# The first two groups' query, key and value products from one load of the slabs, and three stores of kept products moved back

**Profile.** One profiled execution on the slowest core, in us unless ns is written; L12 is line 12 of the kernel. 1 busy time (PEld: TensorE's weight loads), 2 busy tenths in 40 slices (PEclk: granted clock), 3 DMA queues, 4 the chain that ended last, 5 costly groups with the idle time before them and its releaser, 6 DMA issues.

```text
span 2152.8 us, 39548 instructions; the slowest of 8 cores (2131.9 to 2152.8 us)
## 1 busy us (share of the span) xinstructions
PE 2022.6 (94%) x12448; PEld 1008.5 (47%) x12448; DVE 1102.6 (51%) x2167; ACT 970.3 (45%) x2101; POOL 146.9 (7%) x247
## 2 busy tenths in 40 slices
PE   3778999999999999999999999999999999999898
PEld 1334445544555445554455445454455444554443
DVE  4266445563555635556466536555355644455434
ACT  2444354344645455553443345443654436544312
POOL 2000000000000000000000000000000000000000
PEclk8998999999999999999999999999999999999999
DMA  9978759994577632336244633346233543234342
GB/s 206 198 133 217 167 117 188 189 239 158 141 196 187 207 134 93 127 128 216 108 147 154 222 125 110 127 143 211 99 137 129 179 156 124 103 118 148 130 146 116
DMA packets 90192, 332.13 MB, mean 154 GB/s; under 512 B 7480, under 2 KB 47816, under 8 KB 61328
## 3 DMA queue, kind: packets, MB, share of 16 engines
q0 software_dynamic: 70480, 243.62, 41.6%
q1 hardware_dynamic: 19520, 85.98, 11.7%
HBM read 322.32 MB, written 50.33 MB: 173 GB/s over the span
## 4 chain that ended last, share of the span: by engine, by line
PE 77%; DMA 8%; DVE 6%; ACT 5%; issue 5%; ACTq 0%; DVEq 0%; SPq 0%; POOLq 0%
PE pbank L943 20%; PE pbank L935 18%; PE pbank L763 8%; PE pbank L899 5%; PE pbank L801 5%; PE pbank L909 4%; PE pbank L767 3%; PE pbank L927 3%; PE pbank L812 3%; DMA sb_wsl<-w_in 2%; PE pbank L757 2%; DMA sb_wsl<-w_out 2%; DMA wcopy<-sb_VA 1%; DMA sb_wsl<-w_xkv 1%; DMA wcopy<-sb_wsl 1%
## 5 line engine op out<-in xcount | busy, mean ns | idle before, releaser
L1014 ACT ACTIVATE sb_PT<-pbank 128x512 bf16<-128x512 f32 (+3 forms) x640 | 327.9, 532 | 435.8 <-DVE pbank L1191 323.3
L935 PE MATMUL pbank<-sb_hAC,sb_wsl 128*128 128x512 bf16 (+2 forms) x2112 | 455.9, 362 | 4.3 <-DVE sb_hAC L1137 2.1
L943 PE MATMUL pbank<-sb_wsl,sb_big 128*128 128x512 bf16 x1152 | 269.1, 380 | 7.7 <-DVE sb_big L1296 7.6
L935 PEld LDWEIGHTS pbank<-sb_hAC,sb_wsl 128*128 128x128 bf16 x2112 | 187.3, 98 | 186.5 <-issue 23.0
L1284 DVE SCALAR_TENSOR_TENSOR sb_x<-pbank,sb_stat,sb_x 128x512 f32<-128x512 f32 x256 | 191.2, 749 | 162.2 <-PE pbank L943 161.6
L1296 DVE TENSOR_TENSOR sb_big<-sb_rtmp 128x512 bf16<-128x512 bf16 x256 | 108.9, 425 | 318.1 <-ACT sb_rtmp L1082 317.5
L1082 ACT ACTIVATE sb_rtmp<-pbank 128x512 bf16<-128x512 f32 x256 | 152.2, 596 | 193.3 <-PE pbank L935 190.8
L801 PE MATMUL pbank<-sb_QTx,sb_KTx 73*128 73x512 bf16 (+3 forms) x640 | 219.6, 352 | 2.0 <-DVE sb_S_f L1235 0.9
L943 PE MATMUL pbank<-sb_kmT,sb_big 128*128 128x512 bf16 x896 | 207.2, 379 | 0.0
L763 PE MATMUL pbank<-sb_hAC,sb_wsl 128*128 128x512 bf16 x800 | 195.7, 403 | 5.7 <-DMA sb_wsl<-w_in 3.3
L812 PEld LDWEIGHTS pbank<-sb_VA,sb_PT 128*128 128x128 bf16 x2176 | 143.2, 98 | 105.7 <-issue 17.3
(11 more groups left out here) (166 smaller groups left out, 2239.5 us busy)
## 6 DMA issues: line engine op xcount, KB each, us to landing
sb_wsl<-wcopy POOLq DMA_DIRECT2D x146, 1024.0 KB, 5.9
sb_kmT<-wcopy POOLq DMA_DIRECT2D x45, 1024.0 KB, 5.7
wcopy<-sb_wsl SPq DMA_DIRECT2D x19, 1024.0 KB, 9.7
out<-sb_x SPq DMA_DIRECT2D x32, 512.0 KB, 7.1
sb_x<-x SPq DMA_DIRECT2D x28, 512.0 KB, 9.0
sb_xt<-x SPq DMA_DIRECT2D x27, 512.0 KB, 5.9
sb_wsl<-w_up POOLq DMA_DIRECT2D x12, 1024.0 KB, 17.3
sb_kmT<-w_down POOLq DMA_DIRECT2D x8, 1024.0 KB, 15.7
```

The costliest lines, as they stand in the source:

```text
L935: i = e.matmul(bank[:, c0:c1], wk[:, k, cb * 128:(cb + 1) * 128], hAC[:, HC, k, c0:c1], start=k == 0, stop=k == 7)
L943: i = e.matmul(bank[:, :], big[:, k, tsl], wk[:, k, :], start=k == 0, stop=k == 7)
L1014: e.activation(PT[:, j.n % 4, j.c:512], bank[:, j.c:512], AF.Exp).then_inc(S["ex.act"], 1)
```

**Old kernel.**

| | before |
|---|---|
| time, median of 3 runs | 2142.78 us (2142.1 to 2147.8) |
| the profiled execution | 2154.39 us, span of its slowest core 2152.8 us |
| spans of the eight cores | 2131.9 to 2152.8 us |
| PE busy | 2022.6 us (94% of the span) |
| DVE, ACT busy | 51%, 45% |
| store of a first-use slab, 1024 KB | 9.7 us from issue to landing (median) |
| load of four x tiles at the start, 512 KB each | 10.3 us (median) |
| first load of the fourth `w_in` slab issued, after the first slab's store | 31.55 us |

**Computes.**

```python
h = rms_norm(x, norm_mix)
qa, ka, va, qg, kg, vg, glr, rg = split(h @ w_in)          # 1024 -> 3088 columns
o_a = moba_attention(qa, ka, va, rp_table)                 # 8 heads of 64, own block and top 3 past blocks of 256
o_g = rms_norm(gla_chunked(qg, kg, vg, log_a), g_norm) * silu(rg)
x = x + concat[o_a, o_g] @ w_out
kx, vx = split(rms_norm(mem, norm_mem) @ w_xkv)            # 256 memory tokens, 4 heads of 256
x = x + (softmax(rms_norm(x, norm_xattn) @ w_xq @ kx.T / 16) @ vx) @ w_xo
x = x + square(relu(rms_norm(x, norm_mlp) @ w_up)) @ w_down
return rms_norm(x, norm_final)                             # x: 2048 x 1024 for each sequence
```

**Change tried.** Group 1's x tiles are loaded as soon as the third slab of the start has landed, its norms are taken among group 0's v products, and its q, k and v products follow on the same three slabs. The copies of these three slabs to DRAM are issued at group 1's use of them. Group 0's normed input lives in the other half of `hAC`, and the normed memory in a new buffer `hM`; group 1's queries lie in a part of VA not yet used. The three v, q, k slab reads ahead of group 0's `w_out` product fall away. The kept products are staged in the unused half of the keys and in input buffers, each with its own semaphore; three of the stores (`keeplate`) wait until the first `w_out` slab has landed. VA is laid out as 66 elements for each head with the column of ones behind the values.

```diff
+    def project_first_two():
+        n0 = P.n_of("norm2")
+        a = [dict(s=0, g=g) for g in range(2)]
+        w = [P.slab("w_in", 512 * c) for c in range(3)]
+        P.fresh.difference_update(w)
+        for c in range(4):
+            P.add("qp", ..., w=w[0], c=c, xn=n0, **a[0])
+        for c in range(4):
+            P.add("kp", ..., w=w[1], c=c, **a[0])
+        for t in range(4):
+            P.add("vp", ..., w=w[2], t=t, **a[0])
+            norm1("pre", 0, 1, t, ("xt", "px", "h0", "h1")[t])
+            if t:
+                norm2(0, HA, t - 1)
+        norm2(0, HA, 3)
+        n1 = P.n_of("norm2")
+        P.add("memload")
+        P.fresh.update(w)
+        for c in range(4):
+            P.add("qp", ..., w=w[0], c=c, xn=n1, **a[1])
+        for c in range(4):
+            P.add("kp", ..., w=w[1], c=c, **a[1])
+        for t in range(4):
+            P.add("vp", ..., w=w[2], t=t, **a[1])
...
         keys(0)
         project("vx", 1024)
+        project("vx", 1536)
         keys(1)
-        project("vx", 1536)
         values(0)
         values(1)
+        P.add("keeplate")
...
-            steps = project_qkv(i, f.slot if i == 1 else nothing)
-            next(steps)
             if i == 0:
-                P.add("memload")
-            if i >= 2:
-                last_fin(i - 2)
-            next(steps)
-            if i == 1:
+                project_first_two()
+            elif i == 1:
                 P.totals[0] = f.end()
-                P.add("ones")
-                P.ring = [3] + P.ring
-            for _ in steps:
-                pass
+                heads_across()
+                P.ring = P.ring + [3]
+            else:
+                if i == 2:
+                    P.add("ones", at=P.n_of("qk"))
+                for n, _ in enumerate(project_qkv(i, nothing)):
+                    if n == 0:
+                        last_fin(i - 2)
...
-        keep_vw = {(0, 0): keep_AB[:, 0], (0, 1): keep_AB[:, 1], (1, 0): kmT[:, :, :], (1, 1): keep_AB[:, 0]}
+        keep_wk = {(0, 0): KTx[:, 2], (0, 1): KTx[:, 3], (1, 0): hAC[:, HC], (1, 1): hM[:, :, :]}
+        keep_vw = {(0, 0): KTx[:, 2], (0, 1): KTx[:, 3], (1, 0): kmT[:, :, :], (1, 1): hAC[:, HC]}
...
                 elif j.kind == "wk" and j.n % 2 == 0:
-                    if j.n == 16:
-                        e.wait_ge(S["keepA"], 16)
-                        e.wait_ge(S["keepB"], 16)
...
+                elif j.kind == "xsecond":
+                    e.wait_ge(S["w2"], 16)
+                    for t, buf in enumerate(("xt", "px", "h0", "h1")):
+                        e.dma_start(out=tile_in[buf], in_=x_d[0, G + t * 128:G + (t + 1) * 128, :]).then_inc(S[buf], 16)
                 elif j.kind == "memload":
-                    e.wait_ge(S["qp.pe"], 1)
+                    e.wait_ge(S["h1"], 16)
+                    e.dma_start(out=t5b[:].rearrange("p a b -> p (a b)"), in_=t5_d).then_inc(S["t5in"], 16)
...
+                elif j.kind == "keeplate":
+                    e.wait_ge(S["w%d" % P.slot[P.wout][0]], P.arrival[P.wout])
+                    e.dma_start(out=wcopy_d[P.known["wk", (1, 1)]], in_=keep_wk[1, 1]).then_inc(S["kept3"], 16)
+                    for s in range(2):
+                        e.dma_start(out=wcopy_d[P.known["vw", (s, 0)]], in_=keep_vw[0, s]).then_inc(S["kept%d" % (4 + s)], 16)
```

More of the change, by code:

```diff
@@ L25 @@
 TT = 4
-HA, HC = 0, 1
+HA, HC, HM = 0, 1, 2
 @dataclass
@@ L74, in __init__ @@
         self.late = []
+        self.wout = -1
     def n_of(self, kind):
@@ L363, in filler, with memory_products @@
         return Filler(attention(i), 8 * (4 * (i % NG) + 4) + 3, linear(i, norms), 2 + 4 * (10 if norms else 8), totals.get(i))
-    def memory_products(slot, between):
+    def memory_products(slot):
         hn = P.n_of("norm2")
-        calls = iter(range(100))
         def halves(kind, w, n, **kw):
@@ L379, in project @@
                 slot(1, 1)
-                between(next(calls))
         def keys(hp):
@@ L530, in arrange @@
     xload(0, 0, 1, 2, 3)
+    P.add("xsecond")
     for t in range(TT):
@@ L533, in arrange @@
         if t:
-            norm2(0, HA, t - 1)
-    norm2(0, HA, TT - 1)
+            norm2(0, HC, t - 1)
+    norm2(0, HC, TT - 1)
     f = None
@@ L563, in arrange @@
             ws = (P.slab("w_out", 0), P.slab("w_out", 512))
+            P.wout = ws[0] if i == 1 else P.wout
             opened = []
@@ L589, in arrange @@
         if ci < 0:
[L590 to L596, removed]
+            memory_products(f.slot)
             f.end_attention()
@@ L695, in build @@
         QGT, KGT = QKG[:, 0:2, :], QKG[:, 2:4, :]
+        hM = sb("hM", [128, 8, G], BF16)
+        h_in = [hAC[:, HA], hAC[:, HC], hM[:, :, :]]
+        hM_f = hM[:, :, :].rearrange("p a b -> p (a b)").bitcast(F32)
+        QTx2 = VA[:, :, :, :].rearrange("p a h d -> p (a h d)")[:, 8 * 528:8 * 528 + 4096].rearrange("p (h c) -> p h c", c=G)
         hA_f = hAC[:, HA, :, :].rearrange("p a b -> p (a b)").bitcast(F32)
@@ L733, in build @@
         rtmp = sb("rtmp", [128, 2, G], BF16)
-        VA_f = VA[:, :, :, :].rearrange("p a h d -> p (a h d)")[:, 3072:9216].bitcast(F32)
+        K_f = KTx[:, :, :, :].rearrange("p g h c -> p (g h c)")[:, 2 * 4096:4 * 4096].bitcast(F32)
         tile_in = {"xt": xt[:, :], "px": px[:, :, :].rearrange("p a b -> p (a b)").bitcast(F32),
-                   "m0": VA_f[:, 0:D], "m1": VA_f[:, D:2 * D], "m2": VA_f[:, 2 * D:3 * D]}
+                   "h0": hM_f[:, 0:D], "h1": hM_f[:, D:2 * D]}
+        for m in range(4):
+            tile_in["m%d" % m] = K_f[:, m * D:(m + 1) * D]
         rlx = sb("rlx", [128, G], F32)
@@ L750, in pe_program @@
                 gi = j.s * NG + j.g
+                h_of = h_in[HC if gi == 0 else HA]
+                q_of = QTx2 if gi == 1 else QTx
                 tsl = slice(j.t * 128, (j.t + 1) * 128)
@@ L762, in pe_program @@
                     for k in range(8):
-                        i = e.matmul(bank[:, :], wk[:, k, j.c * 128:(j.c + 1) * 128], hAC[:, HA, k, :], start=k == 0, stop=k == 7)
+                        i = e.matmul(bank[:, :], wk[:, k, j.c * 128:(j.c + 1) * 128], h_of[:, k, :], start=k == 0, stop=k == 7)
                     i.then_inc(S[j.kind + ".pe"], 1)
@@ L766, in pe_program @@
                     for k in range(8):
-                        i = e.matmul(bank[:, :], hAC[:, HA, k, tsl], wk[:, k, :], start=k == 0, stop=k == 7)
+                        i = e.matmul(bank[:, :], h_of[:, k, tsl], wk[:, k, :], start=k == 0, stop=k == 7)
                     i.then_inc(S[j.kind + ".pe"], 1)
@@ L772, in pe_program @@
                     for k in range(8):
-                        i = e.matmul(bank[0:16, :], wglr[:, k, :], hAC[:, HA, k, :], start=k == 0, stop=k == 7)
+                        i = e.matmul(bank[0:16, :], wglr[:, k, :], h_of[:, k, :], start=k == 0, stop=k == 7)
                     i.then_inc(S["lr.pe"], 1)
@@ L809, in pe_program @@
                     e.wait_ge(S["ex.act"], j.n + 1)
-                    v0 = (j.h % 2) * 127
                     for q in range(j.c // 128, TT):
                         i = e.matmul(bank[:, q * 65:(q + 1) * 65], PT[:, j.n % 4, q * 128:(q + 1) * 128],
-                                     VA[:, j.t, j.h // 2, v0:v0 + 65], start=j.t == 0 and q == 0, stop=j.t == 4 * j.g + q,
+                                     VA[:, j.t, j.h, 0:65], start=j.t == 0 and q == 0, stop=j.t == 4 * j.g + q,
                                      skip_group_check=True)
@@ L976, in act_program @@
                     e.wait_ge(S["qp.pe"], j.n + 1)
-                    e.activation(QTx[0:64, 2 * j.c, :], bank[0:64, :], AF.Copy, scale=0.125).then_inc(S["qp.act"], 1)
+                    e.activation((QTx2 if gi == 1 else QTx)[0:64, 2 * j.c, :], bank[0:64, :], AF.Copy, scale=0.125).then_inc(S["qp.act"], 1)
                 elif j.kind == "kp":
+                    if j.n == 8:
+                        e.wait_ge(S["kept4"], 16)
+                        e.wait_ge(S["kept5"], 16)
                     e.wait_ge(S["kp.pe"], j.n + 1)
-                    e.copy(KTx[0:64, 2 * j.c, j.g * G:(j.g + 1) * G], bank[0:64, :]).then_inc(S["kp.act"], 1)
+                    e.copy(KTx[0:64, j.g, 2 * j.c, :], bank[0:64, :]).then_inc(S["kp.act"], 1)
                 elif j.kind == "vp":
@@ L1103, in dve_program @@
                     if j.s == 0:
-                        e.tensor_scalar(QTx[64:96, :, :], c31[64:96, :].unsqueeze(2).to_broadcast([32, 8, G]), row_mul, row_add,
-                                        ALU.mult, op1=ALU.add)
-                        e.memset(VA5[:, 0:4, :, 1, :], 1.0)
+                        for q in (QTx, QTx2):
+                            e.tensor_scalar(q[64:96, :, :], c31[64:96, :].unsqueeze(2).to_broadcast([32, 8, G]), row_mul,
+                                            row_add, ALU.mult, op1=ALU.add)
+                        e.memset(VA[:, 0:8, :, 64:65], 1.0)
                         e.memset(glrT[:, :], 1.0)
@@ L1136, in dve_program @@
```

(46 more changed lines are left out.)

72 lines of the change are left out of this document (38 added, 34 removed).

**Predicted.** DMA was taken to bound the kernel up to 100 us, then PE, with gaps, to 230 us. The terms -23 - 9 - 4 + 10 + 3 gave -23 us, so 2120 us, 2106 to 2137 in 8 of 10 cases.

**After the run.** The kernel now needs 1.7% less time.

The changed kernel takes 2109.96 us (median, 2108.39 to 2113.01) where the kernel before takes 2142.78. The ratio is 0.983 with a 95% interval of 0.9804 to 0.9857: about 33 us, or 1.7%, faster. Forecast were 2120 us, 2106 to 2137.

What follows compares the result with a forecast made beforehand.

Steps and rivals of the forecast that it cites:

- the term for the staging of the kept products: Second half of the wk products: of 5.5 us waiting for stores, 4 us were counted as going away.
- The start is bound by transfers, and group 1's products find room there: Up to 100 us DMA bounds; group 1's products run from about 49 to 74 us, partly at the low clock.
- Group 1's products leave 23 us behind, and the slabs that come later give 10 back: Products at 205.0 to 230.8 us go, 23 us; later slabs start kx near 110 us instead of 100, 10 lost.
- The fourth slab can be loaded only after group 1's q products and the store, which is held up behind 3 MB of other transfers: In the start: the fourth slab's load starts near 62 us instead of 31.6, behind memory and bias loads.
- 9 us of norm waits go: Among the kx products: norm waits of 26.7 us less 12.4 and some 5 us at the start, 9 us gone.
- 3 us for the w_out product straight behind the memory values, the late stores hidden: w_out directly follows attention tail and memory values, 3 us lost; late stores, needed some 40 us on, should be hidden.
- Later groups keep their pace: Behind the first 230 us: later groups do the same work at the same pace.

Runs made afterwards that it cites:

- the last pair of runs: On one chip: the changed kernel, 2108.8 us; and the changed kernel with group 1's products late and the ring order of before, 2117.3 us.

**Why the prediction was right, and which of its terms was mis-sized.**

The main cause, as measured: PE's waits were taken out of the first 230 us, by three parts of the change of about equal worth. On one chip, where the kernel before takes 2137 to 2138 us, the kernel with only the new staging and late stores of the kept products takes 2126.3 us, 11 us less. With group 1's norms in the start as well it takes 2118.2, another 8. With group 1's products there too it takes 2105.8, another 12 (there the first three slabs were stored at group 0's use, which changes nothing). On another chip the products were worth 8.5 us (2117.3 to 2108.8). Together that is 29 to 32 us, and 33 us were measured in the result (2142.78 to 2109.96 us, ratio 0.983).

The range, 2106 to 2137 us, held the 2110 us, and the direction was right with a chance of 0.86. The sum of -23 us was 10 short of the 33, and the step that falls short is the term for the staging of the kept products.

- *The start is bound by transfers, and group 1's products find room there.* Right. With the products late, PE stands 20.6 us between 53 and 74 us for the fourth slab; in the changed kernel group 1's products run from 55.5 to 78 us, where 49 to 74 were forecast. The low clock that was expected for them is there only at their start: the granted clock was 0.66 from 50 to 60 us and 1.00 from 60 us on.
- *Group 1's products leave 23 us behind, and the slabs that come later give 10 back.* The net of 13 us was near: 12 us on one chip, 8.5 on the other. The stretch from the first vw product to w_out shrank by 24.8 us and kx came 11.6 us later, so both numbers look right, but the split was not. Of the 24.8 us, 5.5 go with the new staging alone, by which a wait for a store fell away. The products themselves take 19.5 us out of that stretch (43.0 to 23.5 us with the products late and early, on one chip) and give back 5.1 at kx, 4.8 between kx and wk and 2.0 between wk and vw. The forecast had given back nothing behind kx.
- *The fourth slab can be loaded only after group 1's q products and the store, which is held up behind 3 MB of other transfers.* Half right. The load was issued at 64.84 us, where 62 were forecast, and what it waited for last was PE's use of the first slab; the two slabs behind it also waited for PE. The store had landed 2 us earlier. Storing the first three slabs at group 0's use instead, where the first store landed 12 us earlier, left the issue at 64.2 us and the ratio at 0.9849, against 0.983 and 0.9852.
- *9 us of norm waits go.* Right in the time: putting the norms back among the kx products cost 8 to 10 us in two pairs of kernels. Of the waits themselves 4.3 us come back in the start, where they cost little. The 8.4 us by which kx to wk shrank are no proof of this term, as the early products lengthened that stretch by 4.8 us.
- *4 us for the wk products' wait for stores.* This is the term that was mis-sized: with staging and late stores alone the kernel is 11 us faster than before. The kernel before had a second wait for a store, 3.8 us, which the waits of PE list under a transpose (released by ACT's copy of a vw product), and the 5.5 us of the first went whole. I had taken the one row that named the wk products, and not followed who else stood behind a staging buffer. Nor was the clock counted: behind the two waits PE's granted clock was 0.55 from 160 to 165 us and 0.66 from 185 to 190 us on core 0 of the kernel before, and with the new staging it was 1.00 from 140 to 195 us. The order of wk and vx and the new layouts are part of the 11 us too, and their share was not measured.
- *3 us for the w_out product straight behind the memory values, the late stores hidden.* Right by the sum: a wait of 1.6 us for the last head's output, and a wait for the second w_out slab which was 0.5 to 4.4 us before and is 0 to 8.3 us after, by core. What the prediction did not see is what this rests on. With the three stores issued as soon as their products are done, every core waits 13.9 to 17.5 us for that slab and the kernel takes 2123.3 us, 17.5 us more than the 2105.8 us of that chip and 15 more than the changed kernel on the other. By the Trainium skill, "DMA: Bandwidth & Descriptors", section "Queues, rings and completion order", each transfer engine takes turns between the queues that have work for it, packet by packet. The traces agree so far as they show it: the w_out load (GpSimd's queue) took longer with more stores on SyncE's queue beside it.
- *Later groups keep their pace.* Right within 4 us: from group 0's cross attention to the end it is 1863.2 us before, on cores 0 to 3, and 1859.7 after. No run here explains those 3.5 us; two kernels that differ only in the order of the ring's slots differ by 2 us there (1859.7 and 1857.6).

**What to carry to other kernels.**

Where a start is bound by transfers, look for work that needs nothing but what has landed, and count what it gives back behind: here 19.5 us of products moved into a gap of 20 us brought 8.5 to 12. Add up every wait that ends at a staging buffer, also those under another line's name, by following each to the engine that released it and on to what that engine waited for: two such waits, 5.5 and 3.8 us, stood behind most of an 11 us gain, and PE ran at a lower granted clock behind each. And once the products ahead of a load are gone, the load is next in line; stores that nobody needs soon belong behind it (15 to 17.5 us here).

**What the runs showed of the hardware that was not expected.**

- Weight loads of 1024 KB take much longer beside stores of another queue: the two w_out loads took 26.6 us (median, issue to landing, core 0) with the three kept stores issued as soon as they could be, and 16.8 us in the changed kernel (core 6).
- A wait of 4.7 us for a store was followed by a granted clock of 0.55 over the next 5 us, and one of 2.2 us by 0.66 (core 0 of the kernel before), so that taking such waits out gave back more than their length.
- The granted clock of PE was 1.00 from 40 to 50 us in the changed kernel and 0.57 in the kernel before, where PE did nothing in that stretch; group 0's 32 v products took 9.93 us before (granted clock 0.54 from 50 to 60 us, so mostly at 1.2 GHz) and group 1's 32 took 7.07 us after, at 2.4 GHz. By the Trainium skill, "TensorE: Matmul & The Clock Gate", section "Wait — 56ns, not 53.3ns?", matmuls of 512 columns follow each other at about 216 ns at 2.4 GHz and 427 ns at 1.2 GHz; 7.07 us for 32 is 221 ns each, within 3% of the former.
- The changed kernel started kx at 111.5 us (median) in the profiled execution of the result and at 107.5 us in that of the last pair of runs. A difference of 4 us in the start, between two executions of one kernel, is as large as what some experiments look for. Whether the chip makes it was not tested.
